# Carrying both halves of an expert's activations in sixteen 32x512 copies across the pass boundary, with the rows' cast on GpSimd

### What is the reference?

```
def expert_choice_ffn(h, router_w, w_gate, w_up, w_down):     # xf: (1024, 1024), 16 experts
    aff = softmax(xf @ router_w)
    gate, idx = lax.top_k(aff.T, 128)                         # 128 tokens for each expert, 2 trunks of 64
    xs = xf[idx]
    hid = silu(xs @ w_gate) * (xs @ w_up)                     # each expert: 1024 -> 2048
    out = (hid @ w_down) * gate                               # each expert: 2048 -> 1024
    return zeros.at[idx].add(out)
```

### What does the change do?

The two halves' block buffers become one tile of 128x2048, and 16 copies of 32x512 carry both halves at once, 8 of them in i = 30..35 of a pass and 8 in i = 12..15 of the next (before: 16 copies of 32x256 for the even half in i = 22..29, and 16 for the odd half in i = 30..35 and 12..18). The cast of the even half and its rest go from i = 33 to behind i = 15 of the next pass. The cast of the gathered rows to `xt_high` goes from ScalarE (i = 30) to GpSimd. The first and the last passes are changed accordingly.

```diff
-TURN_STEPS = 1 + MOVES
-ODD_MOVES = (6, 8, 9, 11, 12, 14, 15, 16)
+TURN_STEPS = 2 + MOVES
+SPREAD = (0, 1, 2, 3, 5, 6, 8)
@@ GpSimd
+            def rows_high(e):
+                f, i = (0, 29) if e == 2 else (e - 2, 27)
+                pool.wait_ge(rest_done, SLOTS * body_q(f, i) + i % SLOTS + 1)
+                pool.wait_ge(silu_done, 2 * f + 4)
+                pool.wait_ge(rows_turned, e)
+                nc.gpsimd.tensor_copy(xt_high[:, :], turned_rows).then_inc(xth_done, 1)
@@ ScalarE
-            def moves(f, h, lo, hi):
+            def moves(f, lo, hi):
                 if lo == 0:
-                    act.wait_ge(turn_step[h], TURN_STEPS * f + 1)
-                    act.wait_ge(htr_done, 2 * f + 1 + h)
+                    act.wait_ge(turn_step, TURN_STEPS * f + 2)
+                    act.wait_ge(htr_done, 2 * f + 2)
                 for n in range(lo, hi):
...
-                    nc.scalar.copy(to_chunks[columns, :, tokens], from_blocks[tokens, :, columns]).then_inc(turn_step[h], 1)
+                    nc.scalar.copy(to_chunks[columns, :, tokens], from_blocks[tokens, :, columns]).then_inc(turn_step, 1)
+            def carried(e):
+                for i in range(12, 16):
+                    highs(e, i, i + 1)
+                    moves(e - 1, 2 * (i - 8), 2 * (i - 7))
+                moved_high(e - 1, 0, 28)
             with act.Fori(1, E - 2) as f:
-                for i in range(12, 19):
-                    highs(f, i, i + 1)
-                    moves(f - 1, 1, *ODD_MOVES[i - 12:i - 10])
+                carried(f)
+                highs(f, 16, 19)
                 step_silu(2 * f + 2, pairs_before(f) + 16, 0)
-                highs(f, 19, 21)
+                highs(f, 19, 22)
                 moved_high(f - 1, 1, 32)
-                highs(f, 21, 22)
-                for i in range(22, 28):
-                    highs(f, i, i + 1)
-                    moves(f, 0, 2 * (i - 22), 2 * (i - 21))
+                highs(f, 22, 28)
                 step_silu(2 * f + 3, pairs_before(f) + 25, 1)
-                for i in range(28, 30):
-                    highs(f, i, i + 1)
-                    moves(f, 0, 2 * (i - 22), 2 * (i - 21))
+                highs(f, 28, 30)
                 for i in range(30, 36):
                     highs(f, i, i + 1)
-                    moves(f, 1, i - 30, i - 29)
-                    if i == 30:
-                        rows_high(f + 2)
-                    if i == 33:
-                        moved_high(f, 0, 28)
+                    moves(f, *SPREAD[i - 30:i - 28])
                 result(f, pairs_before(f) + 32)
@@ VectorE
             with dve.Fori(1, E - 2) as f:
-                rests(f, 12, 19)
+                rests(f, 12, 16)
+                moved_rest(f - 1, 0)
+                rests(f, 16, 19)
                 step_hidden(2 * f + 2, 0)
                 turn_blocks(f, 0)
...
                 rows_rest(f + 2)
-                rests(f, 31, 34)
-                moved_rest(f, 0)
-                rests(f, 34, 36)
+                rests(f, 31, 36)
```

More of the change, by code:

```diff
@@ L305, in encoder_kernel @@
         acts = (silu, hid)
-        blocks, shuffled = (arena[:, 0, :], arena[:, 2, :]), (arena[:, 1, :], arena[:, 3, :])
+        blocks = arena[:, 0:2, :].rearrange("p i n -> p (i n)")
+        shuffled = arena[:, 2:4, :].rearrange("p i n -> p (i n)")
+        from_blocks = blocks.rearrange("p (m n) -> p m n", n=P)
+        to_chunks = shuffled.rearrange("p (m n) -> p m n", n=P)
         ht = ((ht_high, ht_rest), (odd_high, odd_rest))
@@ L365, in encoder_kernel @@
         scaled = sem("scaled")
-        even_step, odd_step = sem("even_step"), sem("odd_step")
-        turn_step = (even_step, odd_step)
+        turn_step = sem("turn_step")
         rows_scaled = sem("rows_scaled")
@@ L817, in _ @@
                 if e >= 2:
+                    rows_high(e)
                     scatter(e - 2)
                 weigh_rows(e)
+            rows_high(E - 1)
             scatter(E - 3)
@@ L1178, in hidden_high @@
                 nc.scalar.copy(by_halves(ht[odd][0]), turned(banks)).then_inc(hth_done, 1)
-            def moves(f, h, lo, hi):
+            def moves(f, lo, hi):
                 if lo == 0:
-                    act.wait_ge(turn_step[h], TURN_STEPS * f + 1)
-                    act.wait_ge(htr_done, 2 * f + 1 + h)
-                from_blocks = blocks[h].rearrange("p (m n) -> p m n", n=P)
-                to_chunks = shuffled[h].rearrange("p (m n) -> p m n", n=P)
+                    act.wait_ge(turn_step, TURN_STEPS * f + 2)
+                    act.wait_ge(htr_done, 2 * f + 2)
                 for n in range(lo, hi):
@@ L1189, in moves, with last_moves @@
                     tokens, columns = slice(a * QUARTER, (a + 1) * QUARTER), slice(c * QUARTER, (c + 1) * QUARTER)
-                    nc.scalar.copy(to_chunks[columns, :, tokens], from_blocks[tokens, :, columns]).then_inc(turn_step[h], 1)
+                    nc.scalar.copy(to_chunks[columns, :, tokens], from_blocks[tokens, :, columns]).then_inc(turn_step, 1)
+            def last_moves(lo, hi):
+                if lo == 0:
+                    act.wait_ge(turn_step, TURN_STEPS * (E - 2) + 1)
+                for n in range(lo, hi):
+                    a, c = n % QUARTERS, n // QUARTERS
+                    tokens, columns = slice(a * QUARTER, (a + 1) * QUARTER), slice(c * QUARTER, (c + 1) * QUARTER)
+                    nc.scalar.copy(to_chunks[columns, 0:KC, tokens], from_blocks[tokens, 0:KC, columns]).then_inc(turn_step, 1)
             def moved_high(f, h, used):
-                act.wait_ge(turn_step[h], TURN_STEPS * (f + 1))
+                act.wait_ge(turn_step, TURN_STEPS * (f + 1) - (1 if isinstance(f, int) and f == E - 2 else 0))
                 act.wait_ge(pair_used, pairs_before(f) + used)
-                nc.scalar.copy(ht[h][0][:, :], shuffled[h]).then_inc(hth_done, 1)
+                nc.scalar.copy(ht[h][0][:, :], shuffled[:, h * HALF:(h + 1) * HALF]).then_inc(hth_done, 1)
             def result(e, used_by_down):
@@ L1255, in _ @@
             step_silu(2, pairs_before(0) + 18, 0)
-            highs(0, 21, 24)
-            for i in range(24, 30):
+            highs(0, 21, 30)
+            step_silu(3, pairs_before(0) + 27, 1)
+            highs(0, 30, 32)
+            for i in range(32, 36):
                 highs(0, i, i + 1)
[L1259 to L1272, removed]
-            result(0, pairs_before(0) + 32)
+                moves(0, 2 * (i - 32), 2 * (i - 31))
+            result(0, pairs_before(0) + 32)
+            def carried(e):
[3 more added lines that the diff above has]
+                moved_high(e - 1, 0, 28)
@@ L1296, in _ @@
                 result(f, pairs_before(f) + 32)
[L1297 to L1300, removed]
+            carried(E - 2)
+            highs(E - 2, 16, 17)
             moved_high(E - 3, 1, 32)
-            highs(E - 2, 18, 20)
+            highs(E - 2, 17, 20)
             step_silu(2 * E - 2, pairs_before(E - 2) + 16, 0)
[L1304 to L1307, removed]
+            highs(E - 2, 20, 24)
@@ L1308, in _ @@
+            last_moves(0, 3)
             for i in range(D_PAIRS):
                 highs(E - 1, i, i + 1)
-                moves(E - 2, 0, 6 + 2 * i, 8 + 2 * i)
+                last_moves(3 + 3 * i, 6 + 3 * i)
             result(E - 2, pairs_before(E - 1))
-            moves(E - 2, 0, 14, 16)
+            last_moves(15, 16)
             highs(E - 1, D_PAIRS, 5)
@@ L1881, in turn_blocks @@
             def turn_blocks(f, h):
-                if not (isinstance(f, int) and f == 0):
-                    dve.wait_ge(turn_step[h], TURN_STEPS * f)
+                if h == 0 and not (isinstance(f, int) and f == 0):
+                    dve.wait_ge(turn_step, TURN_STEPS * f)
                 dve.wait_ge(hid_done, 2 * f + 3 + h)
-                nc.vector.transpose(blocks[h], acts[h]).then_inc(turn_step[h], 1)
+                nc.vector.transpose(blocks[:, h * HALF:(h + 1) * HALF], acts[h]).then_inc(turn_step, 1)
             def moved_rest(f, h):
                 dve.wait_ge(hth_done, 2 * f + 3 + h)
-                nc.vector.tensor_tensor(ht[h][1][:, :], shuffled[h], ht[h][0][:, :].bitcast(F32), ALU.subtract).then_inc(htr_done, 1)
+                nc.vector.tensor_tensor(ht[h][1][:, :], shuffled[:, h * HALF:(h + 1) * HALF], ht[h][0][:, :].bitcast(F32), ALU.subtract).then_inc(htr_done, 1)
             def rests(e, lo, hi):
@@ L1950, in _ @@
             rows_rest(2)
-            rests(0, 33, 35)
-            moved_rest(0, 0)
-            rests(0, 35, 36)
+            rests(0, 33, 36)
             with dve.Fori(1, E - 2) as f:
-                rests(f, 12, 19)
+                rests(f, 12, 16)
+                moved_rest(f - 1, 0)
+                rests(f, 16, 19)
                 step_hidden(2 * f + 2, 0)
@@ L1966, in _ @@
                 rows_rest(f + 2)
-                rests(f, 31, 34)
-                moved_rest(f, 0)
-                rests(f, 34, 36)
```

(12 more changed lines are left out.)

### What did one profiled run look like?

One profiled execution on the slowest core, in us unless ns is written; L12 is line 12 of the kernel. 1 busy time (PEld: TensorE's weight loads), 2 busy tenths in 40 slices (PEclk: granted clock), 3 DMA queues, 4 the chain that ended last, 5 costly groups with the idle time before them and its releaser, 6 DMA issues.

```text
span 1528.9 us, 22266 instructions
## 1 busy us (share of the span) xinstructions
PE 1514.5 (99%) x7854; PEld 1220.2 (80%) x7854; DVE 1313.6 (86%) x1415; ACT 1232.0 (81%) x1449; POOL 236.1 (15%) x140
## 2 busy tenths in 40 slices
PE   9999999999999999999999999999999999999997
PEld 7888878888873887888888888888888888888886
DVE  7684786685766899999999999999999999999988
ACT  6453656344453799999999999999999999999997
POOL 0000001000022222130312303031230312310003
PEclk9999999999999999999999999999999999999999
DMA  9533548333476999999999999999999999999998
GB/s 347 184 138 123 157 138 286 100 125 99 147 243 233 400 420 389 408 386 406 405 402 400 393 406 394 395 407 405 399 387 404 400 406 399 393 408 382 389 389 355
DMA packets 156406, 498.59 MB, mean 326 GB/s; under 512 B 10880, under 2 KB 36608, under 8 KB 156352
## 3 DMA queue, kind: packets, MB, share of 16 engines
q1 hardware_dynamic: 144624, 461.54, 77.2%
q0 software_dynamic: 9280, 31.07, 6.6%
q10 hardware_dynamic: 2448, 5.25, 1.3%
HBM read 473.70 MB, written 20.97 MB: 324 GB/s over the span
## 4 chain that ended last, share of the span: by engine, by line
PE 87%; ACT 6%; DVE 3%; issue 2%; DMA 1%; SPq 0%; POOLq 0%; ACTq 0%; POOL 0%; DVEq 0%
PE ps L2056 74%; PE ps L2104 4%; ACT w_high L1219 3%; PE ps L2111 2%; PE ps L2215 2%; PE ps L2155 1%; DVE w_rest L1374 1%; ACT arena L1190 1%; PE ps L2373 1%; PE ps L2161 1%; DMA u_rows<-arena 1%; DMA raw<-w_qkv 0%; PE ps L2655 0%; PE ps L2369 0%; PE ps L2391 0%
## 5 line engine op out<-in xcount | busy, mean ns | idle before, releaser
L1374 DVE TENSOR_TENSOR w_rest<-raw,w_high 128x2048 fp32r<-128x2048 f32 x212 | 478.0, 2283 | 30.1 <-ACT w_high L844 16.9
L1219 ACT CAST w_high<-raw 128x2048 fp32r<-128x2048 f32 x184 | 352.4, 1916 | 12.2 <-PE ps L2056 8.6
L2056 PE MATMUL ps<-w_high,xt_high 128*128 128x512 f32 x984 | 307.1, 392 | 2.0 <-DVE ht_rest L1890 1.8
L2056 PE MATMUL ps<-w_rest,xt_high 128*128 128x512 f32 x984 | 304.6, 389 | 0.0
L2056 PE MATMUL ps<-w_high,xt_rest 128*128 128x512 f32 x984 | 304.4, 389 | 0.0
L1374 DVE TENSOR_TENSOR w_rest<-raw_more,w_high 128x2048 fp32r<-128x2048 f32 x92 | 207.2, 2275 | 25.5 <-ACT w_high L1219 25.5
L2056 PEld LDWEIGHTS ps<-w_high,xt_high 128*128 128x128 f32 x984 | 182.6, 188 | 47.2 <-DVE w_rest L1374 7.7
L2056 PEld LDWEIGHTS ps<-w_high,xt_rest 128*128 128x128 f32 x984 | 184.7, 188 | 38.8
L2056 PEld LDWEIGHTS ps<-w_rest,xt_high 128*128 128x128 f32 x984 | 184.7, 188 | 38.6
L1374 DVE TENSOR_TENSOR w_rest<-early,w_high 128x2048 fp32r<-128x2048 f32 x90 | 204.3, 2285 | 8.8 <-ACT w_high L1219 7.8
L1190 ACT COPY arena<-arena 32x256 f32<-32x256 f32 x464 | 187.2, 404 | 11.8 <-DVE arena L1886 1.3
(11 more groups left out here) (316 smaller groups left out, 2276.0 us busy)
## 6 DMA issues: line engine op xcount, KB each, us to landing
raw<-w_down SPq DMA_DIRECT2D x64, 1024.0 KB, 7.6
raw<-w_gate SPq DMA_DIRECT2D x62, 1024.0 KB, 9.0
raw<-w_up SPq DMA_DIRECT2D x62, 1024.0 KB, 8.7
raw_more<-w_down SPq DMA_DIRECT2D x32, 1024.0 KB
early<-w_down SPq DMA_DIRECT2D x32, 1024.0 KB, 8.1
raw_more<-w_gate SPq DMA_DIRECT2D x31, 1024.0 KB
raw_more<-w_up SPq DMA_DIRECT2D x31, 1024.0 KB
early<-w_gate SPq DMA_DIRECT2D x31, 1024.0 KB, 8.2
```

Of the source, the lines that this page charges most:

```text
L1219: nc.scalar.copy(w_high[:, i % SLOTS, :], src).then_inc(high_done, 1)
L1374: nc.vector.tensor_tensor(w_rest[:, j, :], src, w_high[:, j, :].bitcast(F32), ALU.subtract).then_inc(rest_done, 1)
L2056: done = nc.tensor.matmul(out, lhs, rhs, start=start and part == 0, stop=stop and part == 2)
```

### How long did it take before?

| what | value |
|---|---|
| time, median of 3 runs (lowest, highest) | 1532.0 us (1531.9, 1533.05) |
| time of the profiled execution | 1531.03 us, its span 1528.9 us |
| busy over the span: PE, PEld, DVE, ACT, POOL | 99%, 80%, 86%, 81%, 15% |
| busy in 1100 to 1300 us, inside the loop: PE, DVE, ACT, POOL | 200.00, 191.32, 195.69, 42.20 us |
| matmuls in 1100 to 1300 us | 880 |
| granted clock in 1100 to 1300 us | 1.00 |
| DMA in 1100 to 1300 us | 400 GB/s |
| one pass of the loop | 65.6 us |

### Faster or slower?

The kernel now needs 2.4% more time.

The changed kernel takes 1568.09 us (median of 4 runs, 1567.91 to 1569.02) against 1532.53 us for the kernel before (4 runs): a ratio of 1.0235, 95% interval 1.022 to 1.0249, so 35.6 us slower.

A forecast was written before the change was run, and what follows sets the result against it. TensorE was taken to only just bound the loop, with VectorE without slack around pair 20; stalls of 2.5 us in thirteen passes add 32 us, giving 1564 us, range 1546 to 1572 us.

The forecast's parts named there:

- What bounds the loop: In the loop TensorE only just bounds: 24 pairs last 65.5 us, a pass 65.6 us; VectorE lacks slack around pair 20.
- The length of a wide copy: On ScalarE a column costs 0.84 ns, so a 32x512 copy should take about 620 ns.
- The bunch: On ScalarE between casts 12 and 16, eight wide copies replace six narrow: +2.5 us; the even half's cast adds +1.0 us.
- Cast 12 can't start much earlier: On ScalarE, casts 33 to 35 wait for slots, five wide copies and the result follow; 0.3 us allowed.
- VectorE passes it on: Rest 16 comes 3.2 us later; VectorE absorbs 0.5 us before rests 17 and 18, so rests 20 and 22 come 2.7 us later.
- The relieved stretch gives nothing back: The lighter stretch behind the tight spot refills the slots but gives no time back.
- Where TensorE stalls: TensorE, without slack at rests 20 to 22, stalls 2.4 to 2.7 us in each pass.
- TensorE can't use that gain: ScalarE's copies fall from 12.9 to 9.9 us and the rows' cast, about 1 us, leaves, but TensorE gains nothing.
- The sum over the passes: Over the loop, thirteen passes at 2.5 us are 32 us; first and last passes are taken as even.
- The prediction's rival: Wide copies cost little more than narrow, cast 12 starts early, 0.1 us stalls vanish: 1529 us; no separate chance given.

### Why was the prediction right?

The main cause: the change relieves ScalarE over a whole pass but bunches what is left, eight 32x512 copies and the even half's cast, between the casts of weight pairs 12 and 16. There ScalarE has no wait left to absorb it, and VectorE behind it absorbs 0.76 us of 3.64, so TensorE stalls in every pass, which grew from 65.61 to 68.33 us. With four of those eight copies left out and all else as changed, the kernel took 1531.96 us instead of 1568.09 us.

- **What bounds the loop.** The prediction said that TensorE only just bounds it, at 65.5 us for a pass, with VectorE without slack around pair 20. The traces bear this out: a pass was 65.61 us, and in the kernel before with only the cast of the gathered rows moved from ScalarE to GpSimd no weight load waited any more and a pass was 65.30 us.
- **The length of a wide copy.** It was reckoned from two casts at 0.84 ns a column as 620 ns, and measured as 618 ns. The Trainium skill, ScalarE: Activation LUTs, section "What ACT_TABLE_LOAD costs", gives an ACTIVATE with immediate scale and bias on a tile of 128 partitions 186 ns + 0.833 ns an element, by which 512 columns would be an estimated 612 ns. These copies of 32 and casts of 128 partitions agree within 2% (618 ns at 512, 1054 at 1024, 1912 at 2048 columns).
- **The bunch.** Said: eight copies for six narrow ones are +2.5 us, the even half's cast +1.0 us, so casts 12 and 16 lie 13.8 us apart instead of 10.3. Measured: 13.96 us, 3.64 us more than the 10.32 before. That both terms count with nearly their length was shown one by one: four copies fewer (2.6 us) took 36.1 us off the kernel, 2.58 us a pass; the even half's cast cut to 32 columns (0.84 us less) took off 10.7 us, 0.75 us a pass.
- **Cast 12 can't start much earlier.** Said: casts 33 to 35 wait for slots, so it was given 0.3 us. The gain was 0.16 us (3.64 less the 0.76 that VectorE absorbs and the 2.72 that a pass grew). The reason did not hold: the last wait for a slot is that of cast 32 (0.23 us), and from cast 33 on ScalarE's own work sets the pace.
- **VectorE passes it on.** Said: it absorbs 0.5 us, and from there to rest 22 works without a gap. Measured: from rest 16 to rest 20 it takes 12.44 us instead of 13.20, so it absorbs 0.76 us, and a pass grew by 2.72 us. The prediction's terms give 3.5 - 0.3 - 0.5 = 2.7 us. That this fits so closely is luck in part: the terms are off by +0.14, +0.14 and -0.26 us, which cancel. VectorE's own added instruction, the even half's rest, costs nothing: cut to 32 columns, the kernel took 1567.35 us, since VectorE then waited 1.61 instead of 0.58 us for cast 16.
- **The relieved stretch gives nothing back.** Said so, and shown: with the three copies behind casts 30 to 32 left out of the changed kernel, 1.9 us less work a pass, the kernel took 1567.97 us, because ScalarE waits for a slot there and waited longer.
- **Where TensorE stalls: partly missed.** The prediction placed the stall at pairs 20 to 22. The trace shows the longest wait, 1.57 us, already at pair 16, because rest 16 itself is late, then 0.30, 0.84, 0.74 and 0.21 us at pairs 18, 19, 20 and 22, at 18 behind VectorE's product of the half and at the others behind its rests. The sum held because each of these delays runs through the same chain of VectorE up to rest 22, which fixes when TensorE can go on; the placing did not.
- **"TensorE can't use that gain": wrong as a general sentence.** It holds for the relief behind casts 30 to 32, not for the cast of the gathered rows. That cast on GpSimd in the kernel before, alone, brought 1525.74 us (ratio 0.9958, 0.9941 to 0.9974), and putting it back on ScalarE in the changed kernel cost 4.9 us (1573.01 us). The step failed by taking the two parts as one: the copies alone cost 40.7 to 42.4 us, and 4.9 to 6.5 us of that were paid back by GpSimd.
- **The sum over the passes: 4 us low.** The forecast of 1564 us took 2.5 us a pass, though its terms gave 2.7, and first and last passes as even. Thirteen times the missing 0.22 us are 2.9 us. The stretch behind the loop holds the same bunch and grew by 3.4 us between the two profiled executions, while the parts ahead of the first and behind the last `result` (ScalarE's last step of an expert) shrank by 1.0 us together.

The prediction's rival, that wide copies cost little more than narrow ones, fell with the first number, 618 against 403 ns; nor did cast 12 start early, by 0.16 us only.

### What carries over to other kernels?

In a ring of engines joined by a few slots, the sum of an engine's work over a period says little; what counts is the longest stretch without a wait, from the last moment at which the upstream engine waits for a slot to the first dependent instruction for which the bound engine has no slack. In this kernel, work taken out of that stretch paid with nearly its full length, work taken away where the engine waits for a slot paid nothing, and the rows' cast, at the stretch's edge, paid 0.27 of its 1.05 us. That fewer, wider instructions would help where the narrow ones stood or where there is slack follows from this, but no run tried it. Two parts of a change should be timed apart: here one was worth -0.4% and the other +2.7%.

### What did the runs show of the hardware?

GpSimd's cast of 128x1024 f32 to fp32r took 1044 ns, about the same as ScalarE's (1054 ns), while its product of two operands of that size takes 2409 ns (mean of 15). The Trainium skill, GPSIMD Engine Reference, section 4.1 Engine selection, says that with one input GpSimd is roughly at line rate and with two about twice as slow as VectorE; the trace agrees, with 1044 ns for one input, and for two 2409 ns against the 1226 ns of VectorE's subtraction of that size, the even half's rest. The cast ran beside VectorE's product from PSUM, which kept its 1.22 us:

```profile
1106.42 1.22 DVE L1867 TENSOR_TENSOR xh<-ps,xh 128x1024 f32<-128x1024 f32 x1
...
1106.57 1.05 POOL L823 CAST xt_high<-v 128x1024 fp32r<-128x1024 f32 x1 [8.05 <-DVE w_rest L1376]
```

No run placed it beside one of VectorE's rests, which read two operands from SBUF, so whether it would be slower there was not tried.
